# A 31-tap depthwise convolution moved wholly onto TensorE as a four-phase block convolution, with a chunk-wise start and a re-made layer norm

**Trace summary.** One profiled execution on the slowest core, in us unless ns is written; L12 is line 12 of the kernel. 1 busy time (PEld: TensorE's weight loads), 2 busy tenths in 40 slices (PEclk: granted clock), 3 DMA queues, 4 the chain that ended last, 5 costly groups with the idle time before them and its releaser, 6 DMA issues.

```text
span 2659.8 us, 36980 instructions
## 1 busy us (share of the span) xinstructions
PE 2456.7 (92%) x14763; PEld 2355.2 (89%) x14763; DVE 1350.2 (51%) x1238; ACT 524.4 (20%) x923; POOL 769.0 (29%) x400
## 2 busy tenths in 40 slices
PE   3999995799999999999989989889999999999996
PEld 3988884699999999999989967689999999999996
DVE  3688887644443344444364656644444443344444
ACT  2322222321101101110120057512111101101113
POOL 1132220422333333333323123322333333333320
PEclk9999897799999999999999979988999999999998
DMA  4200000111111111111111020011111111111111
GB/s 123 73 24 24 24 24 2 47 39 40 48 47 40 47 47 47 43 44 47 47 32 40 17 60 1 9 32 40 41 48 47 47 47 40 47 47 47 44 35 70
DMA packets 156782, 110.93 MB, mean 42 GB/s; under 512 B 6488, under 2 KB 142056, under 8 KB 156600
## 3 DMA queue, kind: packets, MB, share of 16 engines
q1 hardware_dynamic: 155504, 103.10, 14.9%
q10 hardware_dynamic: 1219, 7.01, 0.9%
HBM read 105.20 MB, written 8.10 MB: 43 GB/s over the span
## 4 chain that ended last, share of the span: by engine, by line
PE 82%; DVE 9%; issue 3%; ACT 3%; DMA 1%; ACTq 1%; DVEq 0%; POOL 0%
PE PS L1427 53%; PE PS L1445 15%; PE PS L1540 5%; DVE CONV L793 2%; PE PS L1318 2%; PE PS L1479 2%; PE PS L1349 2%; PE PS L1321 1%; DVE X L694 1%; DMA WK<-in_state_conv 1%; ACT WK L1176 1%; DVE WK L889 1%; PE PS L1596 1%; PE PS L1562 1%; DVE WK L667 1%
## 5 line engine op out<-in xcount | busy, mean ns | idle before, releaser
L1427 PE MATMUL PS<-H,W 128*128 128x344 f32 x9504 | 1531.3, 323 | 49.3 <-DVE H L869 21.9
L1427 PEld LDWEIGHTS PS<-H,W 128*128 128x128 f32 x9504 | 1517.7, 190 | 55.9 <-issue 41.2
L451 POOL CAST W<-RAW 128x1024 fp32r<-128x1024 f32 x176 | 193.2, 1097 | 1571.1 <-issue 763.7
L1445 PE MATMUL PS<-MID,W 128*128 128x344 f32 x3168 | 513.7, 323 | 20.4 <-DVE X L694 10.5
L1445 PEld LDWEIGHTS PS<-MID,W 128*128 128x128 f32 x3168 | 504.5, 190 | 26.9 <-DVE X L694 16.5
L453 POOL TENSOR_TENSOR W<-RAW,W 128x1024 fp32r<-128x1024 f32 x176 | 476.7, 2709 | 14.1
L694 DVE TENSOR_TENSOR X<-PS,X 128x1032 f32<-128x1032 f32 (+1 forms) x184 | 226.2, 1230 | 231.2 <-PE PS L1445 183.4
L793 DVE SCALAR_TENSOR_TENSOR CONV<-WK,PAR,CONV 128x1024 f32 (+1 forms) x152 | 224.2, 1475 | 18.0 <-DVE CONV L793 2.1
L913 DVE TENSOR_TENSOR WK<-PS,WK 128x1032 f32<-128x1032 f32 x44 | 54.2, 1233 | 300.0 <-PE PS L1427 297.7
L1183 ACT ACTIVATE MID<-WK 128x1032 fp32r<-128x1032 f32 x44 | 47.0, 1069 | 678.2 <-DVE WK L915 678.2
L889 DVE TENSOR_TENSOR WK<-PS,WK 128x1032 f32<-128x1032 f32 x44 | 54.3, 1233 | 223.9 <-PE PS L1427 223.8
(11 more groups left out here) (178 smaller groups left out, 1530.4 us busy)
## 6 DMA issues: line engine op xcount, KB each, us to landing
RAW<-in_ffn_w_in SPq DMA_DIRECT2D x176, 256.0 KB, 3.8
RAW<-in_ffn_w_down SPq DMA_DIRECT2D x88, 256.0 KB, 3.7
RAW<-in_conv_w_pw SPq DMA_DIRECT2D x48, 256.0 KB, 4.0
RAW<-in_attn_w_qkv SPq DMA_DIRECT2D x24, 256.0 KB, 3.8
XIN<-in_x_prompt SPq DMA_DIRECT2D x8, 512.0 KB, 11.1
RAW<-in_attn_w_o SPq DMA_DIRECT2D x32, 128.0 KB, 2.8
out_y_prompt<-YOUT SPq DMA_DIRECT2D x8, 512.0 KB
WK<-in_const_rope ACTq DMA_DIRECT2D x1, 1032.0 KB, 5.3
```

The costliest lines, as they stand in the source:

```text
L451: nc.gpsimd.tensor_copy(W[:, slot, 0, :], RAW[:, slot, :]).then_inc(s_hi, hi.up())
L1427: last = matmul(PS[:, 3 * side + c, 0:CH], W[:, slot, wp, k * P:(k + 1) * P], H[:, hp, k, c * CH:(c + 1) * CH], start=(k == 0 and q == 0), ...
L1445: last = matmul(PS[:, 3 * side + c, 0:CH], W[:, slot, wp, t * BANK + m * P:t * BANK + (m + 1) * P], MID[:, t, hp, c * CH:(c + 1) * CH], st ...
```

**Timings so far.**

| | us |
|---|---|
| median of 3 runs | 2662.21 (2658.35 to 2663.65) |
| the profiled execution's own time | 2661.61 |
| its span, first to last instruction | 2659.8 |
| TensorE busy | 2456.7 (92%) |
| VectorE busy | 1350.2 (51%) |
| ScalarE busy | 524.4 (20%) |
| GpSimd busy | 769.0 (29%) |

**Task.**

```
a    = h @ w_pw1 + b_pw1                          # h = rmsnorm(x), 1024 -> 2048
glu  = a[..., :1024] * sigmoid(a[..., 1024:])
full = concat([hist, glu], axis=1)                # 30 rows of history
conv = sum_k w_dw[k] * full[t + k] + b_dw         # 31 taps, one filter per channel
c    = silu(layernorm(conv))                      # over the 1024 channels
out  = c @ w_pw2 + b_pw2;  x = x + out
```

**Modification.**

1. **All 31 taps on TensorE.** The tokens are split into four phases (token mod 4) of 256 columns, SPP. For a group g of 32 channels, PB holds 32 channels x 4 phases on the 128 partitions, so that one matmul with a 128x128 matrix makes four neighbouring tokens from four neighbouring inputs; 9 lags cover the 31 taps. A tile takes 4 groups x 9 lags x 3 passes = 108 matmuls of 256 columns (`convolve`). The taps of VectorE, the tap and the diagonals of ScalarE are gone.
2. **Relay by DMA.** GL is split by phases into GS (`glu_lo`), 16 DMAs on SP's queue move it (32 partitions x 2 x 256) into PB (`relay_in`); behind each group ScalarE takes the result from PSUM to CP and issues 4 DMAs that bring the rows back to channel order in CONV (`take_conv`), 16 to a tile.
3. **Matrices.** VectorE expands the lag matrices of a group from a table by a product with a block diagonal, 2 TENSOR_TENSOR of 128x1152 to a group (`expand`). The tables are made once: 32 small copies on ScalarE, two operations on VectorE.
4. **The order.** The convolution of tile i-1 runs behind both dense tiles of tile i. These loops are written out, not `Fori`.
5. **Layer norm.** The mean of the first tile is taken as a shift (`first_sum`, `first_mean`), each tile is shifted when its rows are back (`shift_tile`), squared by ScalarE (`square_conv`), and GpSimd sums both (`add_conv`). At the end `column_sums` gives sums and squares by token on 128 x 9 values, the root and reciprocal are on 128 x 9, the mean is broadcast by matmul, and VectorE does all subtractions and products. The first two tiles of w_pw2 run step by step together (`dense_pair`).
6. **Start.** SP brings one weight tile, the first half of the prompt, the second weight tile, the second half, and only then the conv history and the FFN rows. TensorE waits for the parameter rows alone, turns the first half, and then runs the first chunk of the first weight tile in turns with the units of the second half; the two tiles go chunk by chunk, and history and FFN rows are turned between ("rows later").
7. **Memory.** PB and the matrices EB lie where X lies: X is written to DRAM (`x_spill`, 4.2 MB) after the start and read back behind the last convolution.

```diff
@@ TensorE, the start @@
-            for u, (half, m) in enumerate(XUNITS):
...
-            dense(0, 0, wait_h=True, hooks={1: ffn_rows})
-            pe.wait_ge(s_trr, trr.next())
-            token_sums()
-            dense(1, 1, hooks={2: broadcast, 5: broadcast_samples})
+            for u in range(KT):
+                turn_unit(u)
...
+            for k in range(KT):
+                pe.wait_ge(s_xlo, k + 1)
+                last = first_pass(0, 0, k)
...
+                turn_unit(KT + k)
...
+            for k in range(KT):
+                first_pass(1, 0, k)
...
+            for k in range(KT):
+                pe.wait_ge(s_h, h.next())
+                for slot in range(2):
+                    first_pass(slot, 1, k)
+                if k == 1:
+                    history_rows(0)
+                if k == 4:
+                    history_rows(1)
+                if k == 7:
+                    ffn_rows()
...
+            token_sums()
+            for k in range(KT):
+                last = first_pass(1, 2, k)
...
+                if k == 3:
+                    broadcast()
+                if k == 6:
+                    broadcast_samples()
@@ TensorE, the convolution @@
+            def convolve():
+                for g in range(NGR):
+                    if ev.due(1):
+                        pe.wait_ge(s_ev, ev.at(1))
...
+                    pe.wait_ge(s_eb, eb.next())
+                    pe.wait_ge(s_in[g], inn[g].next(16 * NPH))
+                    for j in range(NLAG):
+                        for q, (wp, gp) in enumerate(PASSES):
+                            last = matmul(PS[:, 6 + g % 2, (g // 2) * SPP:(g // 2 + 1) * SPP],
+                                          EB[:, g % 2, wp, NPH * (NLAG - 1 - j):NPH * (NLAG - j), :].rearrange("p a b -> p (a b)"),
+                                          PB[:, gp, g, PAD - j:PAD - j + SPP],
...
+                    last.then_inc(s_td, td.up())
@@ SP @@
+            def relay_in(i):
+                sp.wait_ge(s_gs, i + 1)
+                for g in range(NGR):
+                    if i > 0:
+                        sp.wait_ge(s_td, NGR * (i - 1) + g + 1)
+                    for r in range(NPH):
...
+                        sp.dma_start(dst, src).then_inc(s_in[g], 16)
@@ VectorE, one tile @@
+            for i in range(KT):
+                dve.wait_ge(s_mm, mm.next())
+                if i > 0:
+                    for g in range(NGR):
+                        dve.wait_ge(s_in[g], 16 * NPH * i)
+                v.tensor_tensor(chunks(TG), side(0), chunks(RS), ALU.mult).then_inc(s_pr, pr.up())
...
+                v.scalar_tensor_tensor(GL, TA, par(i, R_B1), SIG, ALU.add, ALU.mult).then_inc(s_glu, 1)
+                if i > 0:
+                    expand(i - 1, 2)
+                if 0 < i < KT - 1:
+                    expand(i - 1, 3)
+                glu_lo(i)
...
+                expand(i, 0)
+                expand(i, 1)
...
+                if i >= 2:
+                    shift_tile(i - 1)
@@ ScalarE @@
+            def take_conv(i):
+                for g in range(NGR):
+                    act.wait_ge(s_td, NGR * i + g + 1)
+                    F_(CP[:, g, :], PS[:, 6 + g % 2, (g // 2) * SPP:(g // 2 + 1) * SPP], ACT.Identity,
+                       bias=BDW4[:, NGR * i + g:NGR * i + g + 1]).then_inc(s_ev, 1)
+                    act.wait_ge(s_ev, NGR * i + g + 1)
+                    for r in range(NPH if i < KT - 1 else NPH // 2):
+                        q = NPH - 1 - r
+                        act.dma_start(conv_rows(i, g, q), CP[q * PCH:(q + 1) * PCH, g, :]).then_inc(s_out, 16)
```

605 lines of the change are left out of this document (374 added, 231 removed).

**Outcome.** Run time went down by 3.5%.

| | before | changed |
|---|---|---|
| median | 2660.37 us, 4 runs (2658.35 to 2663.65) | 2566.32 us, 4 runs (2561.95 to 2574.69) |
| ratio | | 0.9649, 95% interval 0.9622 to 0.9676 |
| the profiled execution | 2661.61 us, span 2659.8 | 2574.69 us, span 2572.9 |

The account below looks back on a forecast made before the run. TensorE was taken as busy nearly throughout, with holes at the start and layer norm and mutual waits with VectorE in the convolution stage. Savings of 22.8 + 42.0 + 26.2 = 91.0 us gave 2570.6 us, range 2534 to 2616.

Parts of the forecast that it names:

- Term 1: Start, to the end of the first tile pair: 72.4 us instead of 95.2, 22.8 saved.
- So the first half (3.0 MB with the rows beside it) lands near 11 us and the second (5.7) near 23.: Start: landing times of the prompt's halves, from 3.4 MB moved at 12 us and 5.9 MB at 24 before.
- With landing times as late as XIN's last, 26.1 us from issue, still 15: Start: lower bound, 15 us saved if loads land as late as the prompt's last did before; upper bound 27.
- Term 2: Convolution stage, first to last tile pair's end: 260.0 us instead of 302.0, 42.0 saved.
- I take the row of the same width, 0.15: Convolution stage: a 256-column matmul priced at 0.15 us from a traced row of 64 rows and 256 columns.
- the line: Convolution stage: line through 344 columns (0.159 us) and 512 (0.232), giving 0.121 at 256; the 0.12 end of the price.
- The first rival: Convolution stage: narrow matmuls at 0.121 us, not 0.150, 25 us less, 2546 us; chance 0.15.
- The cover: Convolution stage: work hidden beside a 39.1 us turn; relay room 5 us on VectorE's side, 17 on TensorE's.
- a wait of the stage's own: Rival, convolution stage: relay, expansions or GpSimd's port hold TensorE 4 us a turn, 2600, up to 2640 with 8; chance 0.18.
- serial DMAs: Rival, convolution stage: relay DMAs land one behind another, 3.6 us each, 58 us a turn, 2720 us; chance 0.05.
- Term 3: Layer norm, last dense tile to the end of the second w_pw2 tile: 89.0 us instead of 115.2, 26.2 saved.
- One wait of 0.8: Layer norm, convolution of tiles 6 and 7: a single 0.8 us wait, for the expansion behind tile 6's shift.

Follow-up runs that it names:

- history_later: Changed kernel with the history and FFN rows loaded behind the spill of X, into the prompt's place, and turned in tile 1: 2554.81 us.
- relay_twice: Changed kernel with a second transfer of the same bytes to a DRAM scratch array behind each relay transfer, waits covering both: 2586.01 us.
- ln_order: Changed kernel with VectorE making the last two lag matrices of tile 7 ahead of the mean of tile 6: 2565.64 us.
- ln_order_act: Changed kernel with the order of `ln_order`, and ScalarE taking the first two groups of tile 7 out of PSUM before squaring tile 6: 2570.41 us.

**Why the prediction was right, and its terms were not.**

The forecast was 2570.6 us and the median 2566.32, because three errors of size nearly cancel: -9.1, +21.8, -9.6. The mechanisms of the start and the stage were named right and their sizes weren't; in the layer norm two of the three waits weren't named. Of the prediction's own signs of being right, only TensorE at 1.0 busy and clock 1.0 came: the first pair ended at 81.55 and not near 72, a turn took 35.5 us and not 39, 27 convolution matmuls 3.2 us and not 4.05, and the layer norm 96.0 us to the end of the second w_pw2 tile and not less than 90. One of its signs of being wrong came too, the second half of the prompt later than 30 us (33.6).

**Term 1, the start: 13.7 us saved in place of 22.8.** The mis-sized step is "So the first half (3.0 MB with the rows beside it) lands near 11 us and the second (5.7) near 23." It divided bytes by the rate of before; the rows that TensorE wants first had landed at 19.05 and the second half at 33.6, with the last H half 11.4 us behind the forecast, at 44.4 in place of 33. Bytes moved as forecast by 24 us (240 and 252 GB/s), but which bytes landed by then the sum didn't say. With the 1.4 MB of history and FFN rows out of the way (`history_later`) the wait for the second half was gone. From there to the sums it was 4.7 us shorter than forecast, and 2.4 us longer behind them. "TensorE does its last chunk of the first tile and waits for some 7 us" was right, 7.39, and `history_later` shows that this was the part to mend. "With landing times as late as XIN's last, 26.1 us from issue, still 15" was the nearer end: 13.7 lies 1.3 below it.

**Term 2, the stage: 63.8 in place of 42.0.** The step was "I take the row of the same width, 0.15", out of the bounds 0.12 and 0.16. It measured 0.120, the end "the line": 6 x 108 x 0.030 = 19.4 of the 21.8 us. The other 2.4 are mostly that the sum added whole durations, 22.9 and 16.2, where the groups overlap: from start to start they are 22.73 and 12.79. The first rival ("narrow matmuls stream at the line's rate", 0.15) described this term exactly. The argument against the line, that narrow ones have a floor, was true in itself, but the floor is 0.113 and 256 columns are above it. The 109 ns that the prediction takes from the Trainium skill, "TensorE: Matmul & The Clock Gate", section "Back-to-back issue gap", don't hold in this stream either: each matmul has its own weight load, and the row has 120. The row of 0.15 was a group of six, and the same trace would have shown that its matmuls start 0.12 apart behind the first.

The cover: the relay had 0.8 us of room on VectorE's side (5 forecast; it lands near 236.6, by 224.17 + 10.32 + 2.1, and is wanted at 237.36) and 11.4 beyond that on TensorE's (12 forecast). An issue takes 0.60 us, not 0.4, and the copies 2.07 and 2.00, for the step of four; a landing is 2.1, not 3.6. TensorE was busy for 50.00 of 50 us at clock 1.0, as the list of signs had it, and lags added cost their full price. The rivals of a wait of the stage's own and of serial DMAs are refuted by this and by `relay_twice`.

**Term 3, the layer norm: 16.6 in place of 26.2.** "One wait of 0.8" was 9.2 us in three waits. (Nor did it count in the sum: eight groups of 4.05 and 0.8 are 33.2, and the prediction has 32.5.) The convolution ended 38.7 us behind the last gate tile in place of 32.5: 8.4 for the waits, 6.5 less for 216 matmuls at 0.12, and some 4 for a clock that was 0.75 to 0.85 there. Of the chain behind, the sums took 17.9 in place of 16.8, the first H 13.4 in place of 11.4 behind them, the pair 26.0 as forecast, and the wait for the third weight tile 2.50 in place of 2.3. What `ln_order` and `ln_order_act` showed is why no such wait can be priced alone here: behind the lag matrices stands the copy out of PSUM, behind it GpSimd's sum, behind it the clock, each within some 2 to 6 us of the other. Some 4 us of the term lie in the scatter that goes with its clock, 93.2 to 100.7 us around this execution's 98.5.

That the prediction was right is therefore luck in part: its range of 2534 to 2616 holds each term's error by itself, and the forecast's nearness to the median is the errors' signs.

**What to carry to other kernels.**

Price a matmul that streams behind its own weight load from a row that does the same: here a line through 344 and 512 columns, above a floor of 0.113 us, was right to 1%, and the row of the same width was 25% off, because it was a group of six divided by its count. Take the distance of matmuls inside a group. Where a stage's engines wait for each other in turns, a wait's label names only the last of several causes: two orders that each took one away gave nothing, and what paid was to take 1.4 MB and 3.5 us of copies that nothing needed yet out of the start. A sum that comes right says nothing on its terms: read the ends of each stretch.

**What the runs showed that I had not expected.**

- An SP issue can stall for long: the four issues of the second half of the prompt took 11.72 us (6.89 to 18.61), eight took 4.05 in the kernel before. It shows with the 16 DMA engines at shares of 0.87 and 0.90; that a full queue holds the issue is my reading, and no run tested it.
- A DMA of 32 partitions within SBUF takes 0.60 us to issue and lands in 2.1 us (2.0 to 4.1), 16 of them in 10.3 + 2 us.
- The clock can fall while TensorE is nearly always busy. It fell near 329 us with 64-row matmuls and near 322 us with 128-column ones, each time behind a wait of 0.36 to 0.55 us and one to two microseconds of busy matmuls, and stayed at 0.50 through the waits of 1.4 and 1.9 us that followed; the full-size ones kept 1.00 behind the same short wait and came back to it behind a longer one. Half of the work per matmul then saved nothing and made the layer norm 8 us longer. Which property counts was not separated, and in the middle of the stage both kinds ran at 1.00.
- With the step of four fp32, ScalarE's copy over 1024 columns goes from 1.06 to 2.07 us and VectorE's subtraction from 1.22 to 2.00. Beside GpSimd's operations VectorE's go from 1.35 to 3.5 us, and GpSimd's from 2.35 to 3.4.
